# Stick-breaking keys and values projected block by block inside the attention stage, with the two heads of a pair side by side

### What is the reference?

```python
u = rmsnorm(h, attn_pre_norm)
q_g, k_g, v_g, a_g, b_g, z_g, q_s, k_s, v_s = split(u @ w_in)
y_g = gated_deltanet(...)                 # 4 heads of 128
y_s = stick_breaking(q_s, k_s, v_s, ...)  # 8 heads of 64
h = h + rmsnorm(concat(y_g, y_s) @ w_out)
h = h + rmsnorm(conv_glu_ffn(rmsnorm(h)))
```

### What was edited?

**Projection stage.** The eight `sb_k` and `sb_v` tiles leave `TILES`: 9 long and 12 short ones are left, and since there are fewer long ones than short ones, the last six tiles are all short. The two tiles multiplied ahead are now `k` tiles, whose taps and SiLU are done in new lines on DVE and ACT. SP also writes all of `u_hi` and `u_lo` to a new DRAM tensor `u_d`, one block and part behind each of the first ten tiles (`spill`; 2 x 8.45 MB).

**Stick-breaking stage, written anew.** The 2064 keys are six blocks, last rows first: 256 keys, four times 384, then 272. For each block SP reads its columns of `u_d`, and PE projects first the values (one product of 24 matmuls with 512 columns for each tile of 128 rows, 17 in all, directly with rows in partitions, so values need no transpose), then the keys (24 matmuls over the block's columns for each of 4 pairs of heads, 24 products in all). The weights, 8 units of 512 KB, are split once at the start.

A unit is (block, pair of heads, half of the queries), with both heads in one instruction where an engine allows it; after block 0 each block has one more unit for the halo: 53 units. For a unit: six matmuls of depth 64, three for each head, the heads in the two halves of the partitions and in two PSUM banks (`scores`); two sigmoids over both heads; one scan for each head, which starts from a column that POOL copies from `carry` (`stick`); POOL's product over both heads, and a copy of the scan's last column into `carry` (`weights`); up to six transposes (`turn`), one eviction; and for each pair of heads in a block products with the values as the stationary factor, 64 columns, and 256 query columns moving, the two heads into the two halves of a PSUM bank (`gather`); DVE adds them up in SBUF. The scores bank pair `z` and the transposes' bank pair `turned` exist once.

`EVENTS` is the order for all engines: each projection product earns 1.4 units, which follow it as soon as their keys are projected. Written out it begins `Pv Pv Pk Pk u0 u1 Pk u2 Pk u3`, has in the middle of a block `Pv u u Pv u Pv u Pk u Pk u u Pk u Pk u`, and ends `Pk u46 Pk u47 u48 ... u52`: 41 products, 53 units, of which five come after the last product's own. At the event of unit n PE does `scores(n)`, `turn(n - 2)` and `gather(n - 3)`, and DVE `evict(n - 2)`, `scan(n)` and `add(n - 4)`. The norm of the output is now squares, Ln and Exp on ACT with the sums from four matmuls with a matrix of ones.

```diff
+KEY_BLOCKS = [(15, 17), (12, 15), (9, 12), (6, 9), (3, 6), (0, 3)]
+KEY_COLS = 3 * P
...
-LONG_TILES = ([("sb_k", 0), ("sb_k", 1)] + [("k", i) for i in range(GH)] + [("v", i) for i in range(GH)]
-              + [("sb_k", 2), ("ab", 0), ("sb_k", 3)] + [("sb_v", i) for i in range(4)])
+LONG_TILES = [("k", i) for i in range(GH)] + [("ab", 0)] + [("v", i) for i in range(GH)]
...
+        def result(m):
+            return stage[:, m, H:] if m < AHEAD else out[:, m % 2, 0:width(m)]
+            def spill(b, part):
+                off, w = IN_BLOCKS[b]
+                sp.wait_ge(ul_ok, 2 * BLOCK_TILES[b][1])
+                src = (u_hi, u_lo)[part][:, :, off:off + w]
+                sp.dma_start(u_d[part, :, :, off:off + w], src.bitcast(F32)).then_inc(u_out, 16)
...
                     store(m)
+                if m < 2 * NB:
+                    spill(m // 2, m % 2)
...
+            dve.wait_ge(tr_ok, 2 * NT)
+            for m in range(AHEAD):
+                dve.wait_ge(acc_used, last_turn[m] + 1)
+                w, o = taps(m), result(m)
+                nc.vector.tensor_scalar(o, out[:, m], w[:, H:H + 1], None, ALU.mult).then_inc(tap_ok, 1)
+                for k in range(1, CONV_W):
+                    dve.wait_ge(tap_ok, m * H + k)
+                    nc.vector.scalar_tensor_tensor(
+                        out=o[:, k:], in0=out[:, m, 0:ROWS - k], scalar=w[:, H - k:H - k + 1],
+                        in1=o[:, k:], op0=ALU.mult, op1=ALU.add).then_inc(tap_ok if k < H else conv_ok, 1)
...
-def stick_breaking(nc, proj, proj_q, norm_col_d, ident_d, strict_d, strict_halo_d, own_head_d, y_t):
+def stick_breaking(nc, u_d, proj_q, w_sb, norm_pair_d, ident_d, head_ones_d, strict_d, strict_halo_d, y_t):
...
+    PROJ = []
+    for b in range(NBLK):
+        PROJ += [("v", b, n) for n in range(len(tiles_of(b)))] + [("k", b, p) for p in range(PAIRS)]
+    UNITS = []
+    for b in range(NBLK):
+        UNITS += [(b, p, f) for p in range(PAIRS) for f in range(2)] + ([(b, HALO_UNIT, 0)] if b else [])
...
+    EVENTS = []
+    credit, j = 0.0, 0
+    for i in range(len(PROJ)):
+        EVENTS.append(("proj", i))
+        credit = min(credit + 1.4, 2.0)
+        while j < NU and credit >= 1 and key_proj(j) < i:
+            EVENTS.append(("unit", j))
+            j, credit = j + 1, credit - 1
+    EVENTS += [("unit", k) for k in range(j, NU + 4)]
...
+            def stick(j):
+                if p == HALO_UNIT:
+                    nc.gpsimd.tensor_copy(c_row[0:HR, r, 0, w:w + 1], carry[0:HR, 2 * PAIRS, 0:1]).then_inc(col_ok, 1)
+                else:
+                    nc.gpsimd.tensor_copy(c_row[:, r, :, w:w + 1], carry[:, 2 * p + f].unsqueeze(2)).then_inc(col_ok, 1)
+            def weights(j):
...
+                pool.wait_ge(scan_ok, j + 1)
+                nc.gpsimd.tensor_tensor(a_row[0:n, r, 0:heads, 0:w], a_row[0:n, r, 0:heads, 0:w],
+                                        c_row[0:n, r, 0:heads, 1:w + 1], ALU.mult).then_inc(att_ok, 1)
+                if p == HALO_UNIT:
+                    nc.gpsimd.tensor_copy(carry[0:HR, 2 * PAIRS, 0:1], c_row[0:HR, r, 0, 0:1]).then_inc(carry_ok, 1)
+                else:
+                    nc.gpsimd.tensor_copy(carry[:, 2 * p + f].unsqueeze(2), c_row[:, r, :, 0:1]).then_inc(carry_ok, 1)
...
+            def sigmoids(j):
+                b, p, f = UNITS[j]
+                r, w = j % ROW_SLOTS, cols(j)
+                n, heads = (HR, 1) if p == HALO_UNIT else (P, 2)
+                act.wait_ge(z_ok, j + 1)
+                if j >= ROW_SLOTS:
+                    act.wait_ge(carry_ok, j - ROW_SLOTS + 1)
+                    act.wait_ge(att_ok, j - ROW_SLOTS + 1)
+                    act.wait_ge(t_ok, j - ROW_SLOTS + 1)
+                nc.scalar.activation(c_row[0:n, r, 0:heads, 0:w], z[0:n, 0:heads, 0:w], ACT.Sigmoid, scale=-float(DH) ** -0.5)
+                nc.scalar.activation(a_row[0:n, r, 0:heads, 0:w], z[0:n, 0:heads, 0:w], ACT.Sigmoid,
+                                     scale=float(DH) ** -0.5).then_inc(sig_ok, 1)
...
+            def scan(j):
+                b, p, f = UNITS[j]
...
+                dve.wait_ge(sig_ok, j + 1)
+                dve.wait_ge(col_ok, j + 1)
+                for e in range(heads):
+                    line = c_row[0:n, r, e, 0:w + 1][:, ::-1]
+                    last = nc.vector.tensor_tensor_scan(out=line, data0=line, data1=limit[:, ::-1], initial=1.0,
+                                                        op0=ALU.mult, op1=ALU.max)
+                last.then_inc(scan_ok, 1)
...
+            for kind, n in EVENTS:
+                if kind == "proj":
+                    if PROJ[n][0] == "k":
+                        keys_low(n)
+                    lo(5 + n)
+                    continue
+                if 0 <= n - 2 < NU:
+                    evict(n - 2)
+                if n < NU:
+                    scan(n)
+                if 0 <= n - 4 < NU:
+                    add(n - 4)
...
+            def project(i):
+                kind, b, n = PROJ[i]
+                s, a = b % 2, acc[i % 2]
+                if i >= 2:
+                    pe.wait_ge(taken_ok, i - 1)
+                    if PROJ[i - 2][0] == "k":
+                        pe.wait_ge(klo_ok, K_PROJ.index(PROJ[i - 2]) + 1)
+                if n == 0 and kind == "v":
+                    pe.wait_ge(*((u_in[s], u_loaded(b)) if b else (u_first[0], 32)))
...
+                    if kind == "v":
+                        unit, c0 = k // 2, off(b, tiles_of(b)[n])
+                        right = [w[:, unit].rearrange("p (k c) -> p k c", k=2)[:, k % 2] for w in (w_hi, w_lo)]
+                        left = [u[:, s, part, k, c0:c0 + P] for part in range(2)]
+                        to = a[:]
+                    else:
+                        right = [u[:, s, part, k, 0:width(b)] for part in range(2)]
+                        left = [w[:, 4 + n, k * P:(k + 1) * P] for w in (w_hi, w_lo)]
+                        to = a[:, 0:width(b)]
+                    for x, (lt, rt) in enumerate(((0, 0), (0, 1), (1, 0))):
+                        last = nc.tensor.matmul(to, left[lt], right[rt], start=(k == 0 and x == 0),
+                                                stop=(k == KT - 1 and x == 2))
+                last.then_inc(proj_ok, 1)
+            def scores(j):
+                b, p, f = UNITS[j]
+                w = cols(j)
+                pe.wait_ge(klo_ok, keys_split(j))
...
+                    for n, (left, right) in enumerate(((q_hi, k_hi), (q_lo, k_hi), (q_hi, k_lo))):
+                        for e in range(2):
+                            dims = slice(e * DH, (e + 1) * DH)
+                            last = nc.tensor.matmul(z[:, e, 0:w], left[dims, p, f * P:(f + 1) * P], right[dims, p, 0:w],
+                                                    start=(n == 0), stop=(n == 2))
+                last.then_inc(z_ok, 1)
...
+            def turn(j):
...
+                for e in range(heads):
+                    for x, t in enumerate(tiles_of(b)[0:n_tiles(j)]):
+                        rows, c0 = ROWS_OF[t][1], off(b, t)
+                        last = nc.tensor.transpose(turned[0:rows, e, x * P:x * P + n], a_row[0:n, r, e, c0:c0 + rows],
+                                                   ident[0:n, 0:n])
+                last.then_inc(t_ok, 1)
...
+            def gather(j):
...
+                    for h in range(SBH):
+                        dims = slice(h % 2 * DH, (h % 2 + 1) * DH)
+                        for x, t in enumerate(tiles):
+                            rows = ROWS_OF[t][1]
+                            last = nc.tensor.matmul(to[dims, h // 2 * HALO:(h // 2 + 1) * HALO],
+                                                    v[0:rows, b % 2 * TILES_IN + x, h * DH:(h + 1) * DH],
+                                                    a_t_halo[0:rows, HALOS.index(j) % 2, x, h * HALO:(h + 1) * HALO],
+                                                    start=(x == 0), stop=(x == len(tiles) - 1))
...
+                    for x, qs, first, final in steps:
+                        rows = ROWS_OF[tiles[x]][1]
+                        for e in range(2):
+                            h = 2 * p + e
+                            last = nc.tensor.matmul(to[e * DH:(e + 1) * DH, qs],
+                                                    v[0:rows, b % 2 * TILES_IN + x, h * DH:(h + 1) * DH],
+                                                    a_t[0:rows, g % 2, e, x, qs], start=first, stop=final)
+                last.then_inc(av_ok, 1)
+            for kind, n in EVENTS:
+                if kind == "proj":
+                    project(n)
+                    continue
+                if n < NU:
+                    scores(n)
+                if 0 <= n - 2 < NU:
+                    turn(n - 2)
+                if 0 <= n - 3 < NU:
+                    gather(n - 3)
```

(48 more changed lines are left out.)

726 lines of the change are left out of this document (318 added, 408 removed).

### What does the profiler show before the change?

One profiled execution on the slowest core, in us unless ns is written; L12 is line 12 of the kernel. 1 busy time (PEld: TensorE's weight loads), 2 busy tenths in 40 slices (PEclk: granted clock), 3 DMA queues, 4 the chain that ended last, 5 costly groups with the idle time before them and its releaser, 6 DMA issues. The chain is left out here.

```text
span 1248.0 us, 17837 instructions; the slowest of 8 cores (1221.9 to 1248.0 us)
## 1 busy us (share of the span) xinstructions
PE 1084.8 (87%) x6898; PEld 976.8 (78%) x6898; DVE 635.7 (51%) x961; ACT 485.7 (39%) x1036; POOL 282.5 (23%) x377
## 2 busy tenths in 40 slices
PE   4999999999999977787899737988989388999996
PEld 4798999899998965567898626887576377999995
DVE  5543445433100002869693426767465437999742
ACT  5532222232231116543333235455221257666642
POOL 3100000000000007751211124244374003444300
PEclk9999999999999998887998957778859688999998
DMA  5451432244311017641111075432000462556561
GB/s 187 137 149 41 113 87 73 72 109 108 110 56 41 35 73 168 155 110 47 38 29 25 1 154 156 130 87 73 1 1 1 142 217 83 175 184 186 184 171 34
DMA packets 83171, 122.99 MB, mean 99 GB/s; under 512 B 36400, under 2 KB 61888, under 8 KB 79120
## 3 DMA queue, kind: packets, MB, share of 16 engines
q1 hardware_dynamic: 83088, 121.86, 35.6%
HBM read 97.78 MB, written 24.05 MB: 98 GB/s over the span
## 5 line engine op out<-in xcount | busy, mean ns | idle before, releaser
L443 PE MATMUL i_acc<-i_u_hi,i_w_hi 128*128 128x384 f32 (+3 forms) x776 | 267.7, 345 | 0.0
L443 PE MATMUL i_acc<-i_u_lo,i_w_hi 128*128 128x384 f32 (+3 forms) x776 | 267.6, 345 | 0.0
L443 PE MATMUL i_acc<-i_u_hi,i_w_lo 128*128 128x512 f32 (+3 forms) x736 | 252.4, 343 | 0.0
L443 PEld LDWEIGHTS i_acc<-i_u_hi,i_w_hi 128*128 128x128 f32 x776 | 147.4, 190 | 12.1 <-DVE i_u_lo L377 0.2
L443 PEld LDWEIGHTS i_acc<-i_u_lo,i_w_hi 128*128 128x128 f32 x776 | 147.3, 190 | 11.6
L443 PEld LDWEIGHTS i_acc<-i_u_hi,i_w_lo 128*128 128x128 f32 x736 | 140.2, 190 | 10.9
L359 DVE TENSOR_TENSOR i_w_lo<-i_w_raw,i_w_hi 128x1024 fp32r<-128x1024 f32 x26 | 31.9, 1226 | 206.8 <-ACT i_w_hi L265 206.8
L1917 DVE TENSOR_TENSOR f_w_lo<-f_w_raw,f_w_hi 128x1024 fp32r<-128x1024 f32 (+1 forms) x76 | 97.0, 1276 | 47.6 <-ACT f_w_hi L1842 47.4
L1677 PE MATMUL s_b_o<-s_v,s_a_t 128*128 128x64 f32 (+1 forms) x528 | 91.5, 326 | 17.7 <-DVE s_a_t L1376 17.6
L1677 PEld LDWEIGHTS s_b_o<-s_v,s_a_t 128*128 128x128 f32 (+1 forms) x528 | 86.5, 244 | 23.0 <-DVE s_a_t L1376 20.9
L1978 PE MATMUL f_b_acc<-f_u_lo,f_w_hi 128*128 128x258 f32 x352 | 100.2, 285 | 0.0
(11 more groups left out here) (236 smaller groups left out, 2154.6 us busy)
## 6 DMA issues: line engine op xcount, KB each, us to landing
f_w_raw<-w_units SPq DMA_DIRECT2D x68, 512.0 KB, 4.0
proj<-i_out SPq DMA_DIRECT2D x16, 1032.0 KB, 5.7
i_w_raw<-w_in SPq DMA_DIRECT2D x29, 512.0 KB, 7.5
s_pair_raw<-proj SPq DMA_DIRECT2D x8, 1032.0 KB, 11.8
i_stage<-h SPq DMA_DIRECT2D x16, 512.0 KB, 4.4
g_chunk<-proj SPq DMA_DIRECT2D x16, 512.0 KB, 5.2
s_k_raw<-proj SPq DMA_DIRECT2D x14, 516.0 KB, 7.9
f_w_raw<-w_units SPq DMA_DIRECT2D x8, 384.0 KB, 4.1
```

Source lines behind the costliest of these rows:

```text
L443: last = nc.tensor.matmul(acc[a % NB][:, 0:w], wt[:, s, k], u[:, k, off:off + w], start=(j == 0), stop=(j == len(parts) - 1))
```

### What were the times without the change?

| | us |
|---|---|
| runs: median of 3 (lowest, highest) | 1270.56 (1246.32, 1282.45) |
| profiled execution: span of its slowest core, core 5 | 1248.0 |
| its other cores | 1221.9 to 1239.3 |
| projection stage, in the span | 0 to 466 |
| delta-net stage | 466 to 725 |
| stick-breaking stage | 725 to 984 |
| FFN stage | 984 to 1248 |

### What did the forecast say?

Projections were bound by PE's products, stick-breaking by a chain of scan, product, transposes and eviction. Projection -177 plus stick-breaking +110 gave -67: 1248 to 1181 us, predicted time set at 1190, range 1150 to 1245.

### Did it help?

Faster: a run takes 5.0% less time than it did.

The changed kernel takes 1189.8 us (median of 5 runs, 1182.6 to 1241.3) against 1251.7 (median of 5) for the kernel before in the same set of runs: a ratio of 0.950 (95% interval 0.945 to 0.955). In a second set of runs, made with the experiments, it was 0.947 (0.944 to 0.951), with a median of 1174.9 us. The prediction had 1181/1248 = 0.946. Medians hold all runs; the ratios leave out those in which one die took longer than the other at a lower clock.

What follows compares the result with a forecast made beforehand.

Steps and rivals of the forecast that it cites:

- Projection stage, -177: Projection stage: eight long tiles leave, -180.7 us, and PE loses 4 near the end; range -181 to -168.
- the wait behind the last long tile's taps: Projection stage's end: weight splits wait for taps and SiLU; PE loses 4 us there, about 2 at the last tile.
- Stick-breaking stage, +110: Stick-breaking stage grows from 259 us to 369 as the projections move in; lower and upper products give +80 and +145.
- PE's work, 325: Stick-breaking stage: projections 186, scores 45, transposes 33.5, value products 61 us, all at clock 1.00; total 295 to 360.
- the pace of weight loads: Scores, transposes and value products: loads follow every 0.12 us and set the pace, so six score matmuls take 0.72.
- wholly side by side: Rival for score and value products: two heads cost one matmul, 295 us of products, kernel 1151 us; chance 0.20.
- the emptying array: Addition to the one-head-behind-the-other rival: shape changes empty the array, 26 us over 53 units, kernel 1242; chance 0.27 with or without.
- Two score matmuls, one for each head: Sign in the scores: the pair takes 0.24 us together if the forecast is right, 0.35 if nothing overlaps.
- The halo's 26: Halo's products with values: 48 records of two columns at 0.11 us, 5.3 for each of five blocks.
- Start 33, bank 8, tail 41: Stick-breaking stage: first scores 33 us in, eight scores-bank waits of about 1 us, 41 us at the end.
- The chain doesn't decide: Stick-breaking middle blocks: the units' chain needs 34 us against PE's 59, so PE decides while projections last.
- the rival's break-even: Low-clock rival, stick-breaking stage's middle 287 us: gain gone at clock 0.81; slower by clock or chain, chance 0.08.

Runs made afterwards that it cites:

- e1: The kernel before with only the writes of the normalized rows' two parts (16.9 MB) added in the projection stage, read by nothing: ratio 1.000 to the kernel before.
- e5: The changed kernel run once more, unchanged, in the second set of runs: ratio 0.947 to the kernel before, median 1174.9 us.
- e6: The changed kernel with the gates' tile as last long tile of the projection stage, seven short tiles behind it: ratio 0.946 to the kernel before.
- e4: The changed kernel with each unit's six score matmuls issued twice, same scores in the end: ratio 0.963 to the kernel before.
- after: The changed kernel as profiled in the first set of runs: median 1189.8 us, ratio 0.950 to the kernel before.
- e3: The changed kernel with all projections of a block first, then all its units, instead of units between projections: ratio 0.981 to the kernel before.
- e2: The changed kernel with all score matmuls of one head before the other's, likewise the products with values: ratio 0.960 to the kernel before.

### Where the prediction held and where it didn't, step by step

The total came out: -67 on the forecast's scale, -71 as the difference of core means (1234.9 to 1163.6). Its parts are -172.9, -6.2, +108.0 and -0.2 there; the forecast had -177, 0, +110, 0. That the total is so near is partly luck: the delta net's -6.2, which the forecast put at nothing and whose cause is open, outweighs what the projection stage missed. The predicted time of 1190 against 1189.8 is luck as well: it holds the FFN's 13 us at the low clock, which nobody forecast, and the second set has 1174.9.

- **Projection stage, -177.** Missed by 4 (means) to 8 (slowest cores). The eight long tiles went at their price, and the writes were hidden (e1). The term that was mis-sized is the wait behind the last long tile's taps: forecast 4 and 2, less 2 for a smaller last store; measured 6.6 and 1.2 on core 0 of e5, and -180.7 + 7.8 = -172.9. PE was to stay without a gap until the stage's end, and that didn't hold. e6 shows that 5.5 us of it were to be had back by order alone.
- **Stick-breaking stage, +110.** On the profiled cores +97.5, as means +108.0. Core 5, on which the forecast stood, had 259 before, the others 242 to 252: a stage's time from the slowest core was 10 us off the mean.
- **PE's work, 325.** 322.9. Scores 0.73 a unit against 0.72, values 1.44 against 1.44: the sizes hit, the reason didn't. The forecast took the pace of weight loads, 0.12 each; what holds is one matmul for two heads and a loss at each change of shape (e4). Two rivals were each half right and cancelled: wholly side by side had 295 us of products, the emptying array 26 more, together 321. By the starts above, a unit loses 0.2 us in its scores (0.73 - 3 x 0.17), nearly 0.2 in its transposes (0.81 - 0.63) and 0.13 in its value products (1.44 - 6 x 0.218): about 0.5, and over 53 units some 26, an estimate. Two score matmuls, one for each head, were to take 0.24 together; they take 0.17, and 0.28 where a change of shape lies ahead of them. Where shapes don't change, the forecast's price is wrong: 0.086 a matmul in e4's second round. The halo's 26 was mis-sized: 4 x 1.70 + 6.2 = 13, of which the low clock made some 2. Six transposes are 0.81 instead of 0.72 with the change ahead of them: 279 take some 37 instead of 33.5. And PE's first products ran at a clock of 0.50 (543.8 to 563.8), so the start held 22.6 us of PE's work instead of the 17 counted. So it is luck that 322.9 lies so near 325.
- **Start 33, bank 8, tail 41.** 36.0, 7.8 and 40.5 on core 2 (first scores at 32 to 38 on the cores of after and e5).
- **The chain doesn't decide.** Right as placed: POOL's product took 1.62 us (forecast 1.63), a column's copy 0.18 (0.2). e3 shows that the interleaving is what hides it.
- **The clock.** 1.00 from 593 to 843 us; the rival's break-even, a mean of 0.81 over the stage's middle, was far. A clock of 0.81 did come, but in the FFN, and it was no part of the change (e5).

### What carries over to other kernels?

A sum can come out from two mistakes that cancel: look inside a unit (starts, pair by pair) before a price is carried to another shape. Two stages of unlike bounds are best merged product by product: here PE's share rose from 80% to 91%, and more than half of the gain hung on the order of events (e3). Judge a stage by the mean over the cores and by a second execution before a change is blamed for it. And read the granted clock of both stretches before two prices are compared: the last halo block's 6.21 us look like the price of a 16-row tile, and nearly 2 of them are the clock's.

### What was not expected of the hardware?

- Matmuls in different halves of the array start out of the program's order: in e2 the second head's first matmul began with the first head's first, ahead of that head's second and third; with six records ahead the overlap was partial (1.93 us against 1.44).
- A granted clock of 0.81, neither of the two levels, for over 100 us of gap-free products in one execution (968 to 1107 us on cores 2 and 3), on two neighbouring cores at a time; in twelve other executions the same products ran at 1.00.
- Products of two columns cost 0.035 us each (1.70/48) at full clock as long as shapes stay, and 0.09 (4.38/48, at 0.96, e2) where 16-row and 128-row tiles alternate; at a clock of 0.50 those cost 0.14 (6.63/48).
